# Scores of a differential attention layer by three rounded products of split queries and keys

### What does this kernel compute?

```python
def _diff_attention(cols, lam_q1, lam_k1, lam_q2, lam_k2, g_head, layer_idx):
    ...
    for i in range(seq // BLOCK_Q):          # BLOCK_Q = 128: four rows of blocks
        end = (i + 1) * BLOCK_Q
        ...
        def probs(qq, kk):
            s = jnp.einsum('bhqd,bhkd->bhqk', qq[:, :, i * BLOCK_Q:end],
                           kk[:, :, :end]).astype(f32) + bias
            return jax.nn.softmax(jnp.where(mask, s, -jnp.inf), axis=-1)

        a = probs(q1, k1) - lam * probs(q2, k2)
        outs.append(jnp.einsum('bhqk,bhkd->bhqd', a.astype(v.dtype), v[:, :, :end]))
```

### What was edited?

For layer 1 each head's queries and keys are split. For head hd, ScalarE makes four high parts (queries and keys of both sets) and VectorE four low parts, which overwrite the queries and keys in place. Three of the four stand in the slot before the scores, one in the slot of the first set. All four rows of both sets are then three products each. Two waits of layers 0 and 3 get a new count, since the semaphore now counts the heads of layer 1 too.

```diff
+        dqk_hi = [at(f"dqk_hi{c}", A0 + (6 + c) * 2 * T * 4, [P, 2, T], F32R) for c in range(2)]
+        qp_lo, kp_lo = ([at(f"{n}p_lo{i}", QKV2 + 8192 * i + o, [P, 2, T], F32R) for i in range(2)] for n, o in (("q", 0), ("k", 4096)))
...
+            def differential_high(hd, m, c):
+
+                act.wait_ge(acc_free, g_in(1) + evicted(unit_of(hd, m), c))
+                if hd:
+                    act.wait_ge(S("d_z"), 2 * hd - 1 + c)
+                a.activation(dqk_hi[c][:, m, :], (qp, kp)[m][hd % 2][:, c, :], ACT.Copy).then_inc(S("qk_hi"), 1)
+
             def differential_slot(s):
+                for hd in at_slot(DZ, s, -1):
+                    for m, c in ((0, 0), (0, 1), (1, 0)):
+                        differential_high(hd, m, c)
+                for hd in at_slot(DZ, s):
+                    differential_high(hd, 1, 1)
...
-                        dve.wait_ge(S("qk_hi"), 2 * (NH2 * idx + h) + m + 1)
+                        dve.wait_ge(S("qk_hi"), 2 * (2 * NH2 * idx + h) + m + 1)
...
+            def differential_low(hd, m, c):
+
+                dve.wait_ge(S("qk_hi"), 2 * NH2 + 4 * hd + 2 * m + c + 1)
+                v.tensor_tensor((qp_lo, kp_lo)[m][hd % 2][:, c, :], (qp, kp)[m][hd % 2][:, c, :], dqk_hi[c][:, m, :].bitcast(F32),
+                                ALU.subtract).then_inc(S("qk_lo"), 1)
+
             def differential_slot(m0, s):
                 if s == DZ[0] - 5:
                     lambda_and_distance()
                 for hd in at_slot(DZ, s, -1):
                     head_bias(hd)
+                    for m, c in ((0, 0), (0, 1), (1, 0)):
+                        differential_low(hd, m, c)
+                for hd in at_slot(DZ, s):
+                    differential_low(hd, 1, 1)
...
-                    pe.wait_ge(S("qk_lo"), 2 * (base + h + 1))
+                    pe.wait_ge(S("qk_lo"), 2 * (2 * base + h + 1))
...
-                        pe.wait_ge(acc_free, g0 + evicted(unit_of(hd, 1), c))
+                        pe.wait_ge(S("qk_lo"), 2 * NH2 + 4 * hd + 3 + c)
                         for i in (0, 2, 3, 1):
-                            e = mm(ps[:, ZQ[i]:ZQ[i] + wq(i)], qp[hd % 2][:, c, P * i:P * i + P], kp[hd % 2][:, c, 0:wq(i)],
-                                   start=i != 2, stop=True, skip_group_check=True)
+                            rows, keys = slice(P * i, P * i + P), slice(0, wq(i))
+                            e = three(ps[:, ZQ[i]:ZQ[i] + wq(i)], dqk_hi[c][:, 0, rows], qp_lo[hd % 2][:, c, rows],
+                                      dqk_hi[c][:, 1, keys], kp_lo[hd % 2][:, c, keys], i != 2, True)
```

### What did one profiled run look like?

One profiled execution on the slowest core, in us unless ns is written; L12 is line 12 of the kernel. 1 busy time (PEld: TensorE's weight loads), 2 busy tenths in 40 slices (PEclk: granted clock), 3 DMA queues, 4 the chain that ended last, 5 costly groups with the idle time before them and its releaser, 6 DMA issues.

```text
span 2979.2 us, 47840 instructions
## 1 busy us (share of the span) xinstructions
PE 2965.0 (100%) x18717; PEld 2651.8 (89%) x18717; DVE 2253.4 (76%) x2775; ACT 1461.9 (49%) x2143; POOL 58.6 (2%) x148
## 2 busy tenths in 40 slices
PE   9999999999999999999999999999999999999999
PEld 8779999888889999878899998788999878899998
DVE  7978888566759887566598874658988557588984
ACT  4476555454345555444455553325555344355554
POOL 6100000000000000000000000000000000000000
PEclk9999999999999999999999999999999999999999
DMA  6122332342133333221333333223333222232332
GB/s 189 49 72 91 100 125 94 111 136 71 56 101 99 99 106 100 92 63 57 104 102 99 99 107 106 85 66 115 102 99 106 93 85 66 62 114 99 105 101 78
DMA packets 256759, 283.30 MB, mean 95 GB/s; under 512 B 11938, under 2 KB 229216, under 8 KB 256616
## 3 DMA queue, kind: packets, MB, share of 16 engines
q1 hardware_dynamic: 256504, 281.28, 29.5%
q10 hardware_dynamic: 112, 0.02, 0.0%
HBM read 279.16 MB, written 4.73 MB: 95 GB/s over the span
## 4 chain that ended last, share of the span: by engine, by line
PE 92%; DVE 4%; POOL 1%; issue 1%; ACT 1%; DMA 0%; ACTq 0%; DVEq 0%; POOLq 0%; SPq 0%
PE ps L2914 40%; PE ps L2539 14%; PE ps L2541 14%; PE ps L2540 14%; PE ps L3268 1%; PE ps L3269 1%; PE ps L3270 1%; PE ps L3175 1%; PE ps L3235 1%; PE ps L3214 1%; PE ps L3254 1%; PE ps L3256 1%; PE ps L3255 1%; PE ps L3104 1%; PE ps L3124 1%
## 5 line engine op out<-in xcount | busy, mean ns | idle before, releaser
L830 ACT ACTIVATE whi<-raw 128x2048 fp32r<-128x2048 f32 (+2 forms) x144 | 246.5, 1712 | 488.2 <-PE ps L2541 409.5
L1501 DVE TENSOR_TENSOR wlo<-raw,whi 128x2048 fp32r<-128x2048 f32 (+2 forms) x144 | 293.5, 2038 | 223.7 <-ACT whi L830 223.4
L2914 PE MATMUL ps<-th,wh 128*128 128x256 f32 x1600 | 453.7, 284 | 0.6 <-DVE wl L1590 0.5
L2914 PE MATMUL ps<-tl,wh 128*128 128x256 f32 x1600 | 452.7, 283 | 0.0
L2914 PE MATMUL ps<-th,wl 128*128 128x256 f32 x1600 | 452.7, 283 | 0.0
L2539 PE MATMUL ps<-hh,whi 128*128 128x512 f32 x896 | 357.3, 399 | 0.2 <-DVE wlo L1899 0.2
L2541 PE MATMUL ps<-hh,wlo 128*128 128x512 f32 x896 | 349.7, 390 | 0.0
L2540 PE MATMUL ps<-hl,whi 128*128 128x512 f32 x896 | 349.3, 390 | 0.0
L2914 PE MATMUL ps<-hh,wh 128*128 128x256 f32 x1200 | 340.1, 283 | 0.2
L2914 PE MATMUL ps<-hh,wl 128*128 128x256 f32 x1200 | 339.6, 283 | 0.0
L2914 PE MATMUL ps<-hl,wh 128*128 128x256 f32 x1200 | 339.6, 283 | 0.0
(11 more groups left out here) (516 smaller groups left out, 6658.6 us busy)
## 6 DMA issues: line engine op xcount, KB each, us to landing
raw<-in_w_ffn_in SPq DMA_DIRECT2D x88, 1024.0 KB, 5.1
raw<-in_w_in SPq DMA_DIRECT2D x59, 1024.0 KB, 5.3
raw<-in_w_ffn_out SPq DMA_DIRECT2D x40, 1024.0 KB, 5.1
raw<-in_w_o SPq DMA_DIRECT2D x32, 640.0 KB, 4.4
raw<-in_w_gate SPq DMA_DIRECT2D x11, 1024.0 KB, 5.3
raw<-in_w_up SPq DMA_DIRECT2D x11, 1024.0 KB, 5.3
raw<-in_w_down SPq DMA_DIRECT2D x10, 1024.0 KB, 5.0
raw<-in_w_out SPq DMA_DIRECT2D x4, 1024.0 KB, 5.5
```

Of the source, the lines that this page charges most:

```text
L830: a.activation(whi[:, slot, 0:n], raw[:, slot, 0:n], ACT.Copy).then_inc(hi_made, 1)
L1501: v.tensor_tensor(wlo[:, u % 2, 0:n], raw[:, u % 2, 0:n], whi[:, u % 2, 0:n].bitcast(F32), ALU.subtract).then_inc(lo_made, 1)
L2914: e = mm(bank(b, HALF), wgt[:, q, w], xx, start=start and k == 0 and m == 0, stop=k == KD // 2 - 1 and m == 2, skip_group_check=True)
```

### How fast was the old version?

| what | before |
|---|---|
| time, median of 3 runs | 2980.88 us (2980.76 to 2982.34) |
| time of the profiled execution | 2980.96 us |
| its span, first to last instruction | 2979.2 us |
| granted TensorE clock | 0.999 |
| TensorE busy | 2965.0 us (100%) |
| VectorE busy | 2253.4 us (76%) |
| ScalarE busy | 1461.9 us (49%) |
| chain that ended last | TensorE 92%, VectorE 4% |

### What happened to the run time?

New time over old: 1.0022, so close to no change.

The changed kernel takes 2987.64 us (median of 14 runs, 2986.5 to 2988.49) against 2980.91 us (14 runs, 2980.27 to 2982.34): 6.7 us more, a ratio of 1.0022 with a 95% interval of 1.0015 to 1.0029.

The account below looks back on a forecast made before the run. The prediction took TensorE, busy nearly all the time, to set the pace. It added 6.4 us of waiting to the time before, with nothing for the products, and expected 2987.3 us, range 2983.3 to 2990.3.

Parts of the forecast that it names:

- 6.4 us of waiting: TensorE's waits in layer 1: about 1.4 us for head 0, 2.0 plus 0.5 each for heads 1 and 2, none for head 3.
- the products: TensorE's scores in layer 1: a set takes 1.83 to 2.30 us instead of 2.16; eight sets change by -2.6 to +1.1 us.
- the upper end: Layer 1's eight score sets cost 1.1 us more, with three 128-wide products at 0.22 us each, the plain product's time.
- TensorE's waits decide: Where the change acts, TensorE is busy nearly all the time; every microsecond it gains or waits should reach the end.
- Head 0's first scores wait for three subtractions: Layer 1: subtractions behind the bias end near 1292.4, TensorE begins its scores at 1291.00; about 1.4 us of waiting.
- The sums of squares of heads 0 and 1 wait for an addition: Copies for heads 1 and 2 push VectorE's addition back 2.6 us; TensorE has 0.7 us slack, waits about 2.0 each.
- The second scores of heads 1 and 2 wait for the fourth subtraction: It delays adding the bias to the first scores, for which the second set waits; estimated 0.5 us more each.
- the price of a 128-wide rounded product: Each of three products replacing a plain one in layer 1's scores costs 0.06 us by columns to 0.22 us.

### Why was the prediction right, and where two of its terms missed?

The main cause of the slowdown of 6.7 us: the copies and subtractions that split the queries and keys stand in front of work for which TensorE waits, in the in-order queues of ScalarE and VectorE. With ScalarE's first three copies of each head moved one slot ahead, and nothing else, the kernel took 2984.34 us instead of 2987.64, and TensorE lost 3.60 us less in layer 1. The amount of work is not the cause: that run does the same work.

The forecast of 2987.3 us is the time before plus 6.4 us of waiting and nothing else. The prediction worked out -2.6 to +1.1 us for the products and called the upper end likelier, but its sum holds no term for them; with +1.1 it would have been 2988.4 us.

- **That TensorE's waits decide: right.** TensorE was busy nearly all the time before (2965.0 of 2979.2 us). Of the 6.9 us by which the span grew, 5.8 arise in layer 1's attention, and they stay to the end.
- **Head 0's first scores wait for three subtractions, forecast 1.4 us: right.** Behind this set TensorE is 1.28 us later than before, and the set itself gains about 0.26, so it waits 1.5 us. In the changed kernel's trace the last of the three subtractions ends at 1292.56, and the first product starts at 1292.71.
- **The sums of squares of heads 0 and 1 wait for an addition that stands behind the splitting of the next head, forecast 2.0 us each: right in mechanism, slightly large.** They cost 1.76 and 1.80 us, and both vanish when the copies no longer stand behind the squares.
- **The second scores of heads 1 and 2 wait for the fourth subtraction, forecast 0.5 us each: about right.** Behind these sets TensorE is 0.47 and 0.35 us later than ahead of them, and each set gains about 0.26, so the waits are about 0.7 and 0.6. Without the subtractions both sets gain 0.25 us like the others.
- **The products, taken as likelier to cost 1.1 us and put at nothing in the sum: wrong, they gain 2.1.** The step that failed is the price of a 128-wide rounded product. The prediction knew it only between 0.06 us (by columns) and 0.22 (the plain product's time) and leaned to the upper end. Three of them take 0.29 us, so about 0.10 each, and a set of scores takes 1.91 us instead of 2.16. With the three products and no subtractions the kernel took 2979.74 us against 2981.25, and the eight sets gained 0.24 to 0.30 us each.
- **Waits that the prediction left out: 1.5 us.** A projection quarter behind head 1's second scores (0.43 us) and the turns of heads 1 and 2 (0.31 and 0.73) wait for VectorE as well. They don't follow from the delay at the squares, for they stay when the copies are moved ahead and that delay is gone. About half of them, 0.72 us (0.14, 0.31 and 0.27), stays even without the subtractions; what causes that half was not shown.

So the waits in layer 1 add up to 7.9 us (5.8 found in the starts plus 2.1 gained by the products), where 6.4 were forecast, and the products take 2.1 off, where the sum had nothing: 5.8 us. The measured 6.7 has about 0.9 more from outside layer 1. In the profiled pair 0.27 us lie ahead of layer 1's attention and 0.7 in a later feed-forward, where TensorE waits for VectorE. That wait is the same 0.7 us in both runs with copies moved ahead, 0.3 with the splitting and the plain products, and absent without the subtractions; why it arises there was not tried. That the forecast lies within 0.4 us of the measured time is therefore partly luck: +1.5 us of waits and +0.9 from outside layer 1 are made up by a gain of 2.1.

The Trainium skill says in "FP8 and Floating Point Precision", section "TensorE Precision Notes", that true FP32 takes 4 passes through the array. The traces come near it: 1.69 ns a column for the plain set (2.16 us for 1280 columns) against 0.47 for the nine wider products (1.62 us for 3456 columns), a factor of 3.6. At 0.47 ns a column three products of the whole set would take an estimated 1.80 us and save 0.36 of 2.16. The set saved 0.25, since its three 128-wide products took 0.29 us instead of the 0.18 of that estimate.

### What carries over to other kernels?

Where one engine is always busy, price a preparing step on another engine by what stands behind it in its queue, not by its length: find the idle time that ends in a wait and ask whether the new step can run in it or only after it. Here three copies and three subtractions cost 1.8 us a head behind the squares and nothing in the same engines' idle time ahead of them. And look beyond the largest delay: the smaller waits, at the second scores, a projection quarter and the turns, added up to about 2.8 us here and stayed when the delay behind the squares was gone.

### What did the runs show of the hardware that was not expected?

A rounded product of 128 columns is neither as cheap as its columns nor as dear as a plain one: in a row of three, 0.29 us together, the next starts 0.06 to 0.12 us after the one before, while three of 256 columns, twice as wide, take 0.36 us (1299.00 to 1299.36 in the changed kernel's trace, behind the three of 128 at 1297.45). For the row of 128 keys alone three products (0.29 us) thus cost more than the plain one, which takes 0.22 us to the start of the next row in the kernel before. The gain of a set, 0.25 us, comes from the three wider rows, which go from 1.94 us to 1.62 and pay for the narrow one. No run split the wider rows alone.
